# Both modulation chunks of a tile group in front of its products, in the V/K stage of a hybrid decoder step

## The chip, the core and the metric

One core of a Trainium2 chip runs the whole kernel in one launch. The metric is the device time in microseconds (us) of a launch. Six kinds of work go on side by side: TensorE (PE, matmuls; PEld is its weight load), VectorE (DVE), ScalarE (ACT), GpSimd (POOL), and SyncE (SP), which here only issues the DMAs of one long weight stream. Each engine works through its own list of instructions in the order in which they are written; semaphores make one engine wait for another.

## What is computed

One layer of a decoder over 320 tokens (256 of a prompt, 64 of eight sampled sequences). The part that matters here is the modulation and the input projection:

```
m = silu(c) @ w_ada + b_ada            # (9 rows) x 2048 x (6 * 2048), split into shift, scale, gate, ...
h = rms_norm(x, g_pre) * (1.0 + scale) + shift
z = h @ w_in                           # 2048 -> 4096
q, k, v, u = split(z)
```

Attention over prompt and cache, a pooling mixer, an output projection and a squared-ReLU MLP (2048 to 8192 and back) follow, with the same kind of modulation; they are not touched.

## The kernel before

**The stream.** All large weights come as one stream of 544/2 = 272 chunks of 1 MB, laid out on the host in the order of use. SP loads chunk n into buffer `raw[n % 4]` in two halves of 512 KB (L342), in order, and waits for each chunk until the one four places ahead of it in the stream has been used up (`slot_used`, L339). So never more than four chunks are in the chip's memory or on their way.

**Two kinds of chunks.** A *product chunk* is split into two parts before use, so that products come out at float32 accuracy: ACT rounds each half into `w_hi` (L390, it needs the half landed and the product two tile groups back finished), DVE forms the rest `w_lo` (L782). When both rests are made the buffer is free. TensorE then takes three products for each piece (`w_hi` by `h_hi`, `w_hi` by `h_lo`, `w_lo` by `h_hi`). A *modulation chunk* (`ada_chunk`, L1492) is read by TensorE straight from the buffer, four matmuls of 9 columns by 512, two passes each; its buffer is free when TensorE has read it.

**The V/K stage** (L1594 to L1622) goes over four quarters g of the input channels, since a quarter of `h` can only be formed when the modulation of that quarter is there. Each quarter has four tile groups j of four 128-wide output tiles, one for each of four PSUM banks. In a tile group TensorE issues 48 products: halves h = 0, 1 of the chunk, in each two tiles i of 12 products. Each tile waits for its `w_lo` half and for its bank (`bank_free`). After a tile DVE adds the bank to the running sum (`sum_tiles`, L857), which frees the bank for the next tile group.

In the stream three chunks belong to each tile group: its two modulation chunks and its product chunk, in this order (`DENSE_ADA = [[0, 1, 3, 4], [6, 7, 9, 10]]`, `DENSE = [2, 5, 8, 11]`, places in the 12 chunks of a quarter). The two modulation chunks that stand ahead of tile group j in the stream are read by `first_ada(g, use, j)` and `second_ada(g, use, j)`. Four modulation chunks make a block; after it ACT copies the result (L384), TensorE turns it (`ada_turn`, four transposes at L1525) and DVE adds it up (L761, L764). In group j = 3 this leads on to the next quarter's `h` (L827, L420, L809).

**Order on VectorE in a tile group**, which matters below: first both halves of the *next* group's `w_lo`, and only then the four sums of the present group, the first of which frees bank 0 for the next group:

```
                lo_half(*nxt, 0)
                if j < 3:
                    lo_half(*nxt, 1)
                    sum_tiles(g, j, 0)
                sum_tiles(g, j, 1)
```

For j = 3 the first two sums come ahead of the next group's `w_lo`. ACT takes both halves of the next group's `w_hi`, then, for even j, copies a modulation block.

After the stage the Q product follows (`fill_half`, L1538), then transposes of V (L1656) that alternate between two banks, which ACT empties (L481) after it has rounded the next product chunk and copied a bank (L458).

Of the kernel before, what the change touches and what calls it, by code (L numbers as in the profile page):

```python
# [102 lines left out]
def decoder_step(nc, stream, x_cm, c_cm, kc, vc, table_pg, state_cm, w_pool, bias, gains, lam4, trig, consts,  # L103
# [159 lines left out]
    def use_of(use, off):  # L263
        return off % 4, use + off // 4
# [5 lines left out]
    def quarter_use(g):  # L270
        return 2 + 3 * g
# [45 lines left out]
    def first_chunk(c):  # L317

        return FFN_C4, ffn_use(0), FIRST[c], c
# [15 lines left out]
    @block.sync  # L335
    def _(sp):
        with sp.Fori(0, STREAM // 4) as i:
            for s in range(4):
                sp.wait_ge(slot_used[s], 2 * i + 2)  # L339
                for h in range(2):  # L340
                    half = slice(h * 1024, (h + 1) * 1024)
                    sp.dma_start(raw[s][:, half], stream[ds(4 * i + s, 1), :, half].rearrange("a p n -> p (a n)")).then_inc(  # L342
                        raw_loaded[s][h], 16)
        for n, (_, first, end) in enumerate(PIECES):
            wait_piece(sp, n)
            sp.dma_start(y_out[:, first:end, :], x[:, first:end, :]).then_inc(y_stored, 16)
        sp.wait_ge(y_stored, 16 * len(PIECES))
# [3 lines left out]
    def _(act):  # L351
# [99 lines left out]
        def evac_fill(f):  # L451

            c4, _, _, j = fill(f)
            wait_chunk(act, c4, j)
            if f < 8:
                if f:
                    act.wait_ge(roped, 2 * f)
                freed(act.activation(rope[0][:, :], bank[j % 2][:, 0:T], ACT.Copy), j)  # L458
                return
            n, tile = f - 8, U_ORDER[f - 8]  # L460
            if n == 0:
                act.wait_ge(hist_set, 1)
            act.activation(u_p[:, tile, HIST:UP], bank[j % 2][:, 0:NP_], ACT.Copy)
            freed(act.activation(u_s[:, tile, HIST * SEQS:US], bank[j % 2][:, NP_:T], ACT.Copy), j)

            act.wait_ge(bank_free[j % 2], 2 * c4 + (BANK_LEAD + j // 2 + 2))
            act.dma_start(poolp_out[:, tile, :], u_p[:, tile, NP_:UP]).then_inc(pool_stored[n], 16)
            act.dma_start(pools_out[:, tile, :], u_s[:, tile, STEPS * SEQS:US]).then_inc(pool_stored[n], 16)
# [57 lines left out]
        for pr in range(4):  # L526
# [16 lines left out]
            if pr == 3:  # L543
                c4, _, _, j = fill(15)
                act.wait_ge(half_free, 8 * c4 + 2 * j + 5)
                act.dma_start(pool_w[:, :, :, :], w_pool).then_inc(poolw_loaded, 16)
                attn_hi(slice(0, 4), slice(0, NP_), 2)
# [921 lines left out]
    def _(pe):  # L1469
# [22 lines left out]
        def ada_chunk(nb, use, off, a):  # L1492

            slot, u = use_of(use, off)
            if a == 0:
                pe.wait_ge(ada_copied, nb + 1)
            for kk in range(4):
                if kk % 2 == 0:
                    pe.wait_ge(raw_loaded[slot][kk // 2], 16 * (u + 1))
                last = pe.matmul(ADA[32 * kk:32 * kk + NSEQ, :], silu_c[:, 4 * a + kk, :],  # L1500
                                 raw[slot][:, kk * 512:(kk + 1) * 512], start=(a == 0), stop=(a == 3))
            last.then_inc(slot_used[slot], 2)
# [17 lines left out]
        def ada_turn(nb):  # L1520

            pe.wait_ge(ada_copied, nb + 2)
            pe.wait_ge(mod_done, nb + 1)
            for t in range(4):
                last = pe.transpose(MODT[:, t * P:(t + 1) * P], ada_rows[:, t * P:(t + 1) * P], ident)  # L1525
            last.then_inc(sel_done, 1)
# [54 lines left out]
        def first_ada(g, use, pair):  # L1581


            ada_chunk(2 + 2 * g + pair // 2, use, DENSE_ADA[pair // 2][2 * (pair % 2)], 2 * (pair % 2))

        def second_ada(g, use, pair):

            a = 2 * (pair % 2) + 1
            ada_chunk(2 + 2 * g + pair // 2, use, DENSE_ADA[pair // 2][a], a)
# [4 lines left out]
        with pe.Fori(0, QUARTERS) as g:  # L1594
            use = quarter_use(g)
            for j in range(4):
                if j:
                    second_ada(g, use, j)
                else:
                    pe.wait_ge(h_ready, g + 1)  # L1600
                slot, u = use_of(use, DENSE[j])
                for h in range(2):
                    pe.wait_ge(slot_used[slot], 2 * u + (3 + h))
                    q = 2 * (j % 2) + h
                    for i in range(2):
                        pe.wait_ge(bank_free[2 * h + i], 4 * g + (j + 1))
                        for k in range(4):
                            for n, (w, v) in enumerate(((w_hi, h_hi), (w_hi, h_lo), (w_lo, h_hi))):
                                last = pe.matmul(QUARTER_BANKS[2 * h + i][:, 0:T], w[q][:, (4 * i + k) * P:(4 * i + k + 1) * P],  # L1609
                                                 v[:, ds(4 * g + k, 1), :].rearrange("p a t -> p (a t)"),  # L1610
                                                 start=(k == 0 and n == 0), stop=(k == 3 and n == 2))
                        last.then_inc(half_free if i else first_done, 1)
                        if j == 3 and h == 0 and i == 0:
                            ada_turn(3 + 2 * g)
                        if j == 3 and h == 1 and i == 0:
                            second_ada(g + 1, use + 3, 0)
                    if h == 0 and j < 3:
                        first_ada(g, use, j + 1)
                    elif h == 0:
                        first_ada(g + 1, use + 3, 0)  # L1620
                if j == 1:
                    ada_turn(2 + 2 * g)  # L1622

        def fill_half(f, h):

            def chunk_of(nb, use, place, a):
                if nb < PARTED:
                    ada_chunk(nb, use, place, a)
                else:
                    k = 4 * (nb - PARTED) + a  # L1630
                    ada_part_chunk(0, use, place, k, k == 0)

            c4, use, off, j = fill(f)
            adas, done = fill_ada(f)
            if h == 0:
                for nb, place, a in adas[-1:] if f else []:
                    chunk_of(nb, use, place, a)
            product_half(c4, use, off, j, h, h_hi, h_lo, h_wait)
            if h == 0 and f + 1 < 8:
                nb, place, a = fill_ada(f + 1)[0][0]  # L1640
                chunk_of(nb, fill(f + 1)[1], place, a)
            if h == 1 and done is not None and done < PARTED:
                ada_turn(done)
# [104 lines left out]
        for pr in range(4):  # L1748
# [24 lines left out]
            for par in range(2):  # L1773
                pe.wait_ge(v_loaded[par], 32 * (pr + 1))
                for t in range(2):
                    cols = slice((2 * t + par) * P, (2 * t + par + 1) * P)
                    for part in range(PAGES + 1):
                        for j in range(4):
                            h = 4 * t + j
# [90 lines left out]
        for c in range(4):  # L1870
            c4, use, off, j = first_chunk(c)
# [202 lines left out]
```

## Time and profile before

| | us |
|---|---|
| median of 3 runs | 1496.23 (1493.62 to 1498.73) |
| the profiled execution: device time | 1494.64 |
| the profiled execution: span of the trace | 1493.0 |
| PE busy in the span | 1446.6 (97%) |
| DVE, ACT, POOL busy | 799.7, 517.5, 102.9 |
| one pass of the V/K stage (a quarter), four in all | 38.42 to 38.78 |

The span runs from the first to the last instruction in the trace; the device time has 1.6 us more around it. The V/K products begin at 43.7 us and the Q products at 198.7 us of the span.

### The profile page before, as it was taken

Reading aid. Unit: us, or ns where it says so; the run is one execution under the profiler, and the core shown is the slowest. Engines: PE = TensorE matmul, PEld = TensorE weight load, DVE = VectorE, ACT = ScalarE, POOL = GpSimd, SP = SyncE. Lnnn points to the kernel's source line nnn. Section 1 sums busy time; section 2 is a strip of 40 time slices with the busy share of each in tenths; the row PEclk is TensorE's granted clock in tenths of the full one; section 3 lists DMA queues with packets and bytes.
Section 4 is the critical chain, followed back from the end, with each engine's and each line's share of the span. In section 5 each row is a group of like instructions: output and inputs, shape, how many; then the busy total and the mean of one; then the engine's idle time right before and its main releaser. Section 6 shows DMA issues by size and latency. Waiting matters only on the chain.

```text
span 1493.0 us, 26969 instructions
## 1 busy us (share of the span) xinstructions
PE 1446.6 (97%) x10274; PEld 1313.3 (88%) x10274; DVE 799.7 (54%) x1258; ACT 517.5 (35%) x733; POOL 102.9 (7%) x177
## 2 busy tenths in 40 slices
PE   5999999999899998999999999999999999999996
PEld 1777777778588877999998999999999999999996
DVE  2655558856756568665334444333554344445554
ACT  2222233434456445333322333332333232333331
POOL 1000000067410000000000000000000000000002
PEclk9999999999999999999999999999999999999998
DMA  9999988889687777444445544445544444444431
GB/s 366 345 326 323 325 305 318 284 308 360 226 321 257 258 256 248 141 152 158 143 160 200 176 160 148 147 162 185 192 158 144 157 151 141 143 155 152 141 113 71
DMA packets 87880, 316.40 MB, mean 212 GB/s; under 512 B 12176, under 2 KB 12432, under 8 KB 87168
## 3 DMA queue, kind: packets, MB, share of 16 engines
q1 hardware_dynamic: 79200, 287.87, 56.1%
q0 software_dynamic: 5216, 22.51, 4.1%
q10 hardware_dynamic: 3392, 5.01, 0.9%
q8 instruction: 51, 0.84, 0.2%
q14 instruction: 21, 0.17, 0.0%
HBM read 309.56 MB, written 5.80 MB: 211 GB/s over the span
## 4 chain that ended last, share of the span: by engine, by line
PE 83%; DMA 6%; DVE 3%; POOL 2%; issue 2%; ACT 2%; POOLq 1%; SPq 0%; DVEq 0%; ACTq 0%
PE bank L1538 69%; PE bank L1609 7%; DMA raw<-in_stream 4%; PE bank L1500 3%; PE bank L1515 2%; DMA k_pages<-in_kc 1%; DMA pools_out<-u 1%; DMA pool_w<-in_w_pool 1%; ACT w_hi L390 1%; DVE w_lo L782 1%; PE bank L1861 1%; POOLq L1377 0%; POOL win L1396 0%; POOL win L1398 0%; ACT pair L639 0%
## 5 line engine op out<-in xcount | busy, mean ns | idle before, releaser
L390 ACT ACTIVATE w_hi<-raw 128x1024 fp32r<-128x1024 f32 x352 | 361.8, 1054 | 352.8 <-PE bank L1538 232.8
L782 DVE TENSOR_TENSOR w_lo<-raw,w_hi 128x1024 fp32r<-128x1024 f32 x352 | 419.6, 1225 | 117.1 <-ACT w_hi L390 114.9
L1538 PE MATMUL bank<-m_hi,w_hi 128*128 128x320 f32 x1280 | 397.4, 310 | 1.0 <-issue 0.6
L1538 PE MATMUL bank<-m_hi,w_lo 128*128 128x320 f32 x1280 | 395.5, 309 | 0.0
L1538 PE MATMUL bank<-m_lo,w_hi 128*128 128x320 f32 x1280 | 395.5, 309 | 0.0
L1538 PE MATMUL bank<-h_hi,w_hi 128*128 128x320 f32 x1216 | 379.2, 312 | 0.0
L1538 PE MATMUL bank<-h_hi,w_lo 128*128 128x320 f32 x1216 | 375.7, 309 | 0.0
L1538 PE MATMUL bank<-h_lo,w_hi 128*128 128x320 f32 x1216 | 375.7, 309 | 0.0
L1538 PEld LDWEIGHTS bank<-m_hi,w_hi 128*128 128x128 f32 x1280 | 240.3, 188 | 15.0 <-issue 15.0
L1538 PEld LDWEIGHTS bank<-h_hi,w_hi 128*128 128x128 f32 x1216 | 228.2, 188 | 23.2 <-issue 23.2
L1538 PEld LDWEIGHTS bank<-m_lo,w_hi 128*128 128x128 f32 x1280 | 240.3, 188 | 0.0
L1538 PEld LDWEIGHTS bank<-m_hi,w_lo 128*128 128x128 f32 x1280 | 240.3, 188 | 0.0
L1538 PEld LDWEIGHTS bank<-h_lo,w_hi 128*128 128x128 f32 x1216 | 228.3, 188 | 0.0
L1538 PEld LDWEIGHTS bank<-h_hi,w_lo 128*128 128x128 f32 x1216 | 228.3, 188 | 0.0
L1244 DVE TENSOR_TENSOR relu<-relu 128x320 f32<-128x320 f32 x62 | 30.5, 492 | 191.5 <-ACT relu L672 191.5
L672 ACT ACTIVATE relu<-bank 128x320 f32<-128x320 f32 x60 | 26.2, 437 | 292.4 <-PE bank L1538 292.4
L1259 DVE TENSOR_TENSOR back<-bank,back 128x320 f32 (+1 forms) x48 | 23.6, 491 | 171.7 <-PE bank L1538 171.7
L1609 PE MATMUL bank<-h_hi,w_hi 128*128 x256 | 83.0, 324 | 1.4 <-DVE v_cm L857 0.6
L1609 PE MATMUL bank<-h_hi,w_lo 128*128 x256 | 79.1, 309 | 0.0
L1609 PE MATMUL bank<-h_lo,w_hi 128*128 x256 | 79.0, 309 | 0.0
L1609 PEld LDWEIGHTS bank<-h_hi,w_hi 128*128 128x128 f32 x256 | 48.0, 188 | 29.4 <-issue 24.2
L1464 POOL TENSOR_TENSOR back<-back,rstd 128x640 f32<-128x640 f32 (+1 forms) x3 | 3.9, 1314 | 938.1 <-ACT rstd L715 938.1
(237 smaller groups left out, 1095.3 us busy)
## 6 DMA issues: line engine op xcount, KB each, us to landing
raw<-in_stream SPq DMA_DIRECT2D x544, 512.0 KB, 5.0
k_pages<-in_kc POOLq DMA_DIRECT2D x16, 512.0 KB, 9.3
v_pages<-in_vc POOLq DMA_DIRECT2D x16, 512.0 KB, 6.9
x<-in_x_cm ACTq DMA_DIRECT2D x1, 2560.0 KB, 12.2
x<-in_x_cm POOLq DMA_DIRECT2D x1, 2560.0 KB, 10.8
v_out<-v_cm POOLq DMA_DIRECT2D x1, 1280.0 KB, 9.5
k_out<-back POOLq DMA_DIRECT2D x1, 1280.0 KB, 10.2
y_out<-x SPq DMA_DIRECT2D x2, 640.0 KB, 3.0
```

Of the source, the lines that this page charges most:

```text
L390: act.activation(w_hi[2 * (j % 2) + h][:, :], raw[slot][:, h * 1024:(h + 1) * 1024], ACT.Copy).then_inc(hi_ready, 1)
L672: freed(act.activation(relu[j % 2][:, :], bank[j % 2][:, 0:T], ACT.Relu), j)
L782: dve.tensor_tensor(w_lo[q][:, :], raw[slot][:, h * 1024:(h + 1) * 1024], w_hi[q][:, :], ALU.subtract).then_inc(slot_used[slot], 1)
L1244: mine.then(dve.tensor_tensor(relu2[j % 2][:, :], up, up, ALU.mult))
L1259: dve.tensor_tensor(tile, bank[j % 2][:, 0:T], tile, ALU.add).then_inc(bank_free[j % 2], 1)
L1464: mine.then(pool.tensor_tensor(part, part, rstd[:, :].unsqueeze(1).to_broadcast([P, end - first, T]), ALU.mult))
L1500: last = pe.matmul(ADA[32 * kk:32 * kk + NSEQ, :], silu_c[:, 4 * a + kk, :], raw[slot][:, kk * 512:(kk + 1) * 512], start=(a == 0), stop=( ...
L1515: last = pe.matmul(ADA[32 * g:32 * g + NSEQ, :], silu_c[:, a, :], raw[slot][:, g * 512:(g + 1) * 512], start=start, stop=(a == KT - 1))
L1538: last = pe.matmul(bank[j % 2][:, 0:T], w[q][:, k * P:(k + 1) * P], v[:, 8 * h + k, :], start=(h == 0 and k == 0 and n == 0), stop=(h == 1 ...
L1609: last = pe.matmul(QUARTER_BANKS[2 * h + i][:, 0:T], w[q][:, (4 * i + k) * P:(4 * i + k + 1) * P], v[:, ds(4 * g + k, 1), :].rearrange("p ...
L1861: last = pe.matmul(FIRST_BANKS[i][:, 0:T], w[q][:, at_k:at_k + P], v[:, 4 * c + k, :], start=(c == 0 and k == 0 and n == 0), stop=(c == 3 ...
```

## The change

The first of the two modulation chunks of a tile group used to stand in the middle of the tile group before, between its two halves; it now stands in front of its own tile group, next to the second. At the end of a quarter, the two chunks of the next quarter's first group stood inside the last group's products; they now stand behind all of them. The chunks, the products, the stream and the lists of the other engines are the same.

```diff
             for j in range(4):
                 if j:
+                    first_ada(g, use, j)
                     second_ada(g, use, j)
                 else:
                     pe.wait_ge(h_ready, g + 1)
@@
                         last.then_inc(half_free if i else first_done, 1)
                         if j == 3 and h == 0 and i == 0:
                             ada_turn(3 + 2 * g)
-                        if j == 3 and h == 1 and i == 0:
-                            second_ada(g + 1, use + 3, 0)
-                    if h == 0 and j < 3:
-                        first_ada(g, use, j + 1)
-                    elif h == 0:
-                        first_ada(g + 1, use + 3, 0)
                 if j == 1:
                     ada_turn(2 + 2 * g)
+                elif j == 3:
+                    first_ada(g + 1, use + 3, 0)
+                    second_ada(g + 1, use + 3, 0)
```

On TensorE, from the last product of half 0 of group 0 to the first product of group 1. In the names, `raw_52` is buffer 3 and `raw_49` buffer 0, `w_hi_53` and `w_hi_54` are the halves of group 0's chunk, `w_hi_55` is the first half of group 1's. Before:

```order
L1609 MATMUL bank<-h_hi,w_lo_57 128x320
L1499 ISA
L1500 MATMUL bank<-raw_52,silu_c 9x512 x4
L1603 REGISTER_ALU
L1609 MATMUL bank<-h_hi,w_hi_54 128x320
...
L1609 MATMUL bank<-h_hi,w_lo_58 128x320
L1499 ISA
L1500 MATMUL bank<-raw_49,silu_c 9x512 x4
L1603 ISA
L1609 MATMUL bank<-h_hi,w_hi_55 128x320
```

After the change, the same stretch of TensorE's list:

```order
L1610 MATMUL bank<-h_hi,w_lo_57 128x320
L1604 REGISTER_ALU
L1610 MATMUL bank<-h_hi,w_hi_54 128x320
...
L1610 MATMUL bank<-h_hi,w_lo_58 128x320
L1499 ISA
L1500 MATMUL bank<-raw_52,silu_c 9x512 x4
L1499 ISA
L1500 MATMUL bank<-raw_49,silu_c 9x512 x4
L1604 ISA
L1610 MATMUL bank<-h_hi,w_hi_55 128x320
```

The chunk in `raw_52` has moved back over the 24 products of half 1; the chunk in `raw_49` keeps its place.

On TensorE at the end of a quarter, group 3 (halves in `w_hi_55` and `w_hi_56`), before:

```order
L1609 MATMUL bank<-h_hi,w_lo_59 128x320
L1496 ISA
L1499 ISA
L1500 MATMUL bank<-raw_49,silu_c 9x512 x4
L1609 MATMUL bank<-h_hi,w_hi_56 128x320
...
L1609 MATMUL bank<-h_hi,w_lo_60 128x320
L1500 MATMUL bank<-raw_50,silu_c 9x512 x4
L1609 MATMUL bank<-h_hi,w_hi_56 128x320
...
L1594 COMPARE_AND_BRANCH
```

After the change:

```order
L1610 MATMUL bank<-h_hi,w_lo_59 128x320
L1610 MATMUL bank<-h_hi,w_hi_56 128x320
...
L1610 MATMUL bank<-h_hi,w_lo_60 128x320
L1496 ISA
L1499 ISA
L1500 MATMUL bank<-raw_49,silu_c 9x512 x4
L1500 MATMUL bank<-raw_50,silu_c 9x512 x4
L1594 REGISTER_ALU
L1594 COMPARE_AND_BRANCH
```

The chunk in `raw_49` has moved back over 24 products, the one in `raw_50` over 12.

## Rows read from the trace of the kernel before

**Rows 1.** The page: busy time, clock and DMA in 40 slices, chain.

```profile
PE 1446.6 (97%) x10274; PEld 1313.3 (88%) x10274; DVE 799.7 (54%) x1258; ACT 517.5 (35%) x733; POOL 102.9 (7%) x177
PEclk9999999999999999999999999999999999999998
DMA  9999988889687777444445544445544444444431
PE 83%; DMA 6%; DVE 3%; POOL 2%; issue 2%; ACT 2%; POOLq 1%; SPq 0%; DVEq 0%; ACTq 0%
```

**Rows 2.** Busy time by windows, second and fourth pass of the stage.

```profile
81.04:119.66 38.62, 38.48 (x269) 29.99 (x265) 21.59 (x33) 10.40 (x12) 1.43 (x2) 1.00 0.94 325
158.44:196.86 38.42, 38.42 (x269) 29.98 (x265) 19.21 (x31) 10.26 (x11) 0.00 (x0) 1.00 0.95 327
```

**Rows 3.** Waits of SP, 43 to 200 us: us in total, times, longest.

```profile
SPq L342 <- PE bank L1500: 91.1, 32, 4.1
```

**Rows 4.** Waits of ACT, 80 to 199 us, same columns.

```profile
ACT w_hi L390 <- DMA raw<-in_stream: 58.5, 20, 7.7
```

**Rows 5.** The chain in order of time, 40 to 200 us: start, us, what.

```profile
53.18 0.49 DVE v_cm L857
...
53.81 3.76 PE bank L1609 x24
...
62.26 0.44 PE bank L1525 x4
...
81.11 5.50 PE bank L1609 x36
86.61 0.97 PE bank L1500 x8
...
198.88 1.17 PE bank L1538 x8
```

**Rows 6.** Timeline of PE: two chunks in a row, and one alone.

```profile
27.26 1.99 PE L1500 MATMUL bank<-raw,silu_c 128*9 128x512 f32 x16
...
86.54 1.04 PE L1500 MATMUL bank<-raw,silu_c 128*9 128x512 f32 x8
```

**Rows 7.** Timeline of SP behind that single chunk.

```profile
87.79 0.33 SPq L342 DMA_DIRECT2D raw<-in_stream  x1
```

**Rows 8.** The chain in order of time, 100 to 115 us.

```profile
102.81 5.92 DMA raw<-in_stream
...
108.83 1.07 ACT w_hi L390
...
111.07 0.49 DVE back L857
111.60 2.02 PE bank L1609 x12
```

**Rows 9.** Three bursts, then a single chunk: issues (first to last), issue to landing.

```profile
L342 SPq DMA_DIRECT2D raw<-in_stream x4: 333/348/636, 53.4 to 55.0; - x4
DMA to landing us min/median/max: 5.0/6.6/7.6
...
L342 SPq DMA_DIRECT2D raw<-in_stream x4: 332/332/451, 92.5 to 94.1; - x4
DMA to landing us min/median/max: 4.9/6.0/7.1
...
L342 SPq DMA_DIRECT2D raw<-in_stream x4: 333/333/725, 189.1 to 190.7; - x4
DMA to landing us min/median/max: 4.6/5.7/6.8
...
L342 SPq DMA_DIRECT2D raw<-in_stream x2: 333/333/333, 87.8 to 88.3; - x2
DMA to landing us min/median/max: 6.2/6.5/6.9
```

**Rows 10.** The chain in order of time, behind the stage.

```profile
207.13 0.44 ACT rope L458
```

## The prediction

> **What bounds the kernel now.** I began with the page: TensorE is busy 97% of the span at full clock, and the chain that ended last is 83% PE and 6% DMA [rows 1]. So time comes from instructions on TensorE, or from making it wait. The DMA row shows where it might have to: the engines are nearly full over the first 200 us or so, half full later [rows 1]. By windows, a pass of the V/K stage takes 38.42 to 38.62 us with TensorE busy in all of it, or all but 0.14, and with DMA at 94% and 95% [rows 2]. Two things are near their limit there. TensorE is the one that binds.
>
> How near the other is, the waits tell. SP waits 32 times, 91 us in all, for TensorE to give back a buffer that held a modulation chunk (L1500) [rows 3]: the stream isn't limited by its rate but by when buffers come free. ACT waits 58.5 us for halves to land, up to 7.7 us at a time [rows 4]: each product chunk is rounded as soon as it lands. Whatever makes product chunks land later moves `w_hi`, `w_lo` and the sums behind them. The last thing to read is how much of that delay TensorE would feel.
>
> **The gain: fewer switches.** In the chain, 36 products without a break take 5.50 us and 12 more about 1.76 (a third of 5.50 is 1.83, with the slow first one), so 48 take 7.26 [rows 5]. A single chunk between products takes 0.97 to 0.98. Before, a tile group is 24 + chunk + 24 + chunk; 24 products are 3.71 (3.76 behind a stall) [rows 5]: 2 x 3.71 + 2 x 0.98 = 9.38 us. Two chunks in a row took 1.99 us where one takes 1.04, so the second starts 0.95 behind the first [rows 6]. After: 7.26 + 0.95 + 0.98 = 9.19. That is 0.19 us for a pair and 3.0 us for the 16 pairs, if nothing else moved. Groups 1 and 3 have a turn of 0.44 more [rows 5]: 9.63. The turn isn't moved, nor is any instruction of DVE, ACT, POOL or SP.
>
> **The cost: product chunks are asked for later, in a denser burst.** A chunk in the stream is issued when the one four places ahead is used up. The product chunk of group j + 2 waits for the *second* modulation chunk of group j + 1, the chunk ahead of it waits for the *first*. Before, the first was read in the middle of group j, and its successor was on its way half a group earlier; the product chunk then had the queue nearly to itself. After, both are read behind group j's 48 products, and three chunks go out together: modulation, product, modulation. Let S be the start of group j's products behind a stall, j odd (with a turn).
>
> - S to the first chunk of the pair: 7.26 + 0.05 (start behind a stall) + 0.44 = 7.75 us.
> - Chunk start to the issue of its successor: 86.61 in the chain to 87.79, 1.18 us [rows 5, 7]. So the burst starts at S + 8.93.
> - From there to the landing of the fourth half, which is the product chunk's second. Before, two chunks also go out close together (another place in the order, the same sizes). The row gives it: 92.5 to 94.1 us for the issues and 7.1 us more to the last landing, 8.7 us from the first issue; the slowest is 55.0 + 7.6 - 53.4 = 9.2, the fastest 190.7 + 6.8 - 189.1 = 8.4 [rows 9]. Eight bursts in the stage have this shape, six of them between 8.5 and 8.9. In those an earlier chunk is still on its way: its halves, issued at 87.8 and 88.3, take up to 6.9 us and so land until 95.2, behind the burst's start at 92.5 [rows 9]. After the change the burst before starts some 10 us earlier and is nearly gone. I take 8.5, nearer the fast end.
> - From that landing to the next products. It is in the chain once in full: landed at 102.81 + 5.92 = 108.73, rounded by ACT from 108.83, `w_lo` behind it, then the sum at 111.07 that frees bank 0, and products at 111.60: 2.87 us [rows 8]. The sum stands behind both `w_lo` halves in DVE's list, so a late second half holds bank 0 although the bank has long been ready. DVE has nothing else to do then: it is busy 21.6 of 38.6 us [rows 2].
>
> Together S to the start of group j + 2: 8.93 + 8.5 + 2.87 = 20.30 us. Without any wait two groups take 9.19 + 9.63 = 18.82. **So TensorE stalls about 1.5 us in every second group**, ahead of groups 1 and 3. The even groups start 9.63 behind an odd one, and their own chain (from the even group before, without a turn: 19.8 us) is met by then, as two groups now take 20.30. At the end of a quarter the next quarter's `h` is made over the same DVE; a few tenths late there go into the stall of the group behind.
>
> **The sum.** The first stall, ahead of group 1 of the first quarter, is there now: the sum at 53.18 lets products go at 53.81 [rows 5]. Its chunk is issued before the stage, so this start stays. From 53.81 to the Q products at 198.88 [rows 5] is 145.07 us. After: seven steps of 20.30 from there to group 3 of the last quarter, and its own 9.63 + 0.05: 142.1 + 9.68 = 151.78. That is 6.7 us more, the 3.0 us of the gain and the short stalls of before already in it.
>
> Behind the stage one wait gets longer. The second Q chunk is the product chunk of the last burst, which starts 0.75 us ahead of the Q products (1.93 for the pair less 1.18). It lands at 8.5 - 0.75 = 7.75 behind their start, and rounding takes until 7.75 + 0.10 + 1.07 = 8.9 (both terms in [rows 8]). ACT takes the bank and the transposed V (L458, L481) only after that, now at 207.13, 8.25 behind the start [rows 10]. TensorE waits for these copies, so 0.7 to 0.8 us is added. Nothing later absorbs it: attention is fed from here. Sum: 6.7 + 0.8 = **7.5 us slower**, 1502.1 for the profiled execution's 1494.64, and 1503.7 on the median of the runs, which lies 1.6 above that execution.
>
> **A page that says otherwise.** No half of the fastest burst takes less than 4.6 us from issue to landing, and the fourth lands 8.4 us behind the burst's start [rows 9]. The Trainium skill, "DMA: Bandwidth & Descriptors", in the part on fixed and variable cost, gives about 2.0 us fixed and the bytes at 436 GB/s for a transfer; by an estimate from that page four halves would land 6.8 us behind the burst's start. By the page there would be no stall, by the rows there is one.
>
> **The rivals.**
> - *The stalls don't come* (8 in 100). Bursts land by 7.0 us, so two groups take 18.82 us: 7 x 18.82 + 9.68 - 145.07 = -3.7 us, 1492.5. For it: the page above, and the new bursts begin on a nearly empty queue. Against it: the fastest of the eight took 8.4. This one is on the other side of no change; zero is crossed where bursts land in 7.5 us.
> - *Shorter stalls* (13 in 100). Landings at 7.6 to 8.1 us, or more of the loss hidden at the ends: 0 to 4.5 us slower, 1498. For it: the bursts of before carry over a backlog. Against it: none of eight was that fast.
> - *Longer stalls* (14 in 100). Six halves at once, not four, and each burst like the slowest, 9.2 us: steps of 21.0, 7 x 21.0 + 9.68 - 145.07 = 11.6, and 1.5 behind the stage: 13 us, 1509. That every burst is so slow is unlikely; with 8.8 us it is 10 us.
> - *Nothing happens, since the order on TensorE didn't bind* (1 in 100): rows 3 show that these very chunks release the stream.
> - My forecast, 64 in 100: 4.5 to 10 us, 1500.7 to 1506.2.
>
> **How the numbers follow.** About 0.3% of the time, 4.5 us, is what the runs can tell from no change. Faster by more needs more than the whole gain without a stall, which is 3.7: 2 in 100, for a pair that saves more than the rows say. Within: most of the first rival, the second and the fourth, 20. Slower: the forecast and the longer stalls, 78. The range leaves out the first rival and the far part of the third and takes in the upper part of the second: 1498.0 to 1508.5. Each 0.1 us in the time of a burst is worth 0.8 us in the sum, and that is the term with the widest bounds.
>
> **What the profile of the changed kernel would show.** The pairs as sixteen matmul records in one row, about 1.99 us. Passes of about 40.6 us, where 38.4 to 38.8 stand now, TensorE idle some 3 us in each, in two gaps of about 1.5 us that end with DVE's sum (L857) ahead of groups 1 and 3. Issues of the stream in threes, first issue to the fourth landing about 8.5 us. The clock stays full. The later stages have their old lengths. It would be wrong if the waits for L857 stay at a few tenths (then the landing was mis-sized), if ACT waits for TensorE rather than for landings, or if the loss sits at the end of each quarter, where `h` is made, rather than ahead of groups 1 and 3.

## The result, and the profile after

The changed kernel took 1506.5 us (median of 12 runs, 1498.5 to 1511.1), the kernel before 1496.5 us beside it (12 runs). The ratio is 1.0050, with a 95% interval of 1.0034 to 1.0066: slower by 7.5 us, 5.1 to 9.9. The two medians lie 10.0 us apart; the ratio with its interval is what the text goes by. The profiled execution has a span of 1501.1 us, where [rows 1] came from one of 1493.0.

On the page of the changed kernel TensorE has lost 2 us of busy time, and DMA's share of the chain has grown:

```profile
PE 1444.6 (96%) x10274; PEld 1316.3 (88%) x10274; DVE 798.0 (53%) x1258; ACT 517.7 (34%) x733; POOL 102.4 (7%) x177
...
PE 81%; DMA 9%; DVE 4%; ACT 2%; issue 2%; SPq 1%; POOL 1%; POOLq 0%; DVEq 0%; ACTq 0%
```

So the work on TensorE became cheaper and the waits longer. Windows put both into the stage. For the kernel before (first the stretch that the prediction sums over, from the first product of group 1 of the first quarter to the first Q product; then from there to the first chunk of the output projection, number 104 of the stream; then the rest):

```profile
53.81:198.72 144.91, 144.63 (x992) 112.76 (x993) 78.28 (x119) 39.26 (x41) 4.43 (x7) 1.00 0.94 323
198.72:427.24 228.52, 219.96 (x1942) 171.72 (x1941) 154.06 (x327) 93.34 (x194) 74.47 (x139) 1.00 0.84 304
427.24:1492.95 1065.71, 1046.31 (x7136) 1013.75 (x7135) 545.74 (x769) 369.01 (x481) 15.06 (x21) 0.99 0.50 169
```

and for the changed kernel:

```profile
53.64:204.31 150.67, 140.22 (x992) 114.23 (x992) 79.69 (x121) 39.57 (x40) 4.46 (x7) 1.00 0.88 313
204.31:435.57 231.26, 222.89 (x1944) 173.55 (x1941) 150.28 (x324) 93.17 (x194) 73.97 (x139) 0.99 0.84 302
435.57:1501.11 1065.54, 1046.28 (x7136) 1013.72 (x7135) 546.37 (x770) 369.04 (x481) 15.05 (x21) 0.99 0.50 169
```

Read the second and third number of each row, time and TensorE's busy time. In the stage TensorE is busy 4.4 us less (144.63 to 140.22): that is the gain. It idles 10.2 us more (the difference of the two numbers, 0.28 before and 10.45 after): that is the cost. The stretch is 5.8 us longer. From Q to the output projection another 2.7 us are lost, which the experiments below look at; the rest is as it was.

The waits of TensorE from 43 to 215 us, a little more than the stretch, in the changed kernel (us in total, times, longest). Most are for a sum of DVE, the others for a `w_lo`:

```profile
PE bank L1610 <- DVE v_cm L857: 5.5, 7, 1.3
PE bank L1610 <- DVE back L857: 3.8, 4, 1.5
PE bank L1610 <- DVE w_lo L782: 2.6, 4, 0.9
```

SP's waits (43 to 207 us), where [rows 3] had 91.1 us in 32 waits, a buffer at a time. Now there are half as many, 6.3 us long in the mean where they had 2.8, since the buffers come back in pairs:

```profile
SPq L342 <- PE bank L1500: 100.1, 16, 7.5
```

One step of the new rhythm in the chain in order of time (start, us, what), from group 3 of the first quarter to group 1 of the second and on to group 3:

```profile
76.10 5.27 PE bank L1610 x36
81.38 1.02 PE bank L1500 x8
...
82.56 0.33 SPq L342
...
84.13 7.14 DMA raw<-in_stream
91.38 1.07 ACT w_hi L390
...
93.61 0.49 DVE v_cm L857
...
94.25 7.28 PE bank L1610 x48
...
104.71 6.76 DMA raw<-in_stream
111.57 1.07 ACT w_hi L390
...
113.81 0.49 DVE back L857
...
114.34 2.03 PE bank L1610 x12
```

The first chunk of the pair starts at 81.38, its buffer's successor is issued at 82.56 (1.18 later), the product chunk is complete at 91.27, and 2.98 us later, at 94.25, the products start; the next one of the kind is at 114.34, 20.09 on. TensorE's list isn't in this chain from 82.4 to 94.25. It works on group 0 of the quarter in this time, and it waits twice, ahead of group 0 and ahead of group 1 (in brackets the idle time and what ended it):

```profile
84.12 0.41 PE L1610 MATMUL bank<-h_hi,w_hi 128*128 x1 [0.92 <-DVE w_lo L782]
...
94.25 0.38 PE L1610 MATMUL bank<-h_hi,w_hi 128*128 x1 [0.98 <-DVE v_cm L857]
```

### The profile page after: what moved, and what is told of

The parts are those of the page before. It is cut to its first block, busy times and chain, and to the rows that moved or that the text cites. A ratio compares the mean times of both kernels' runs of the same rounds, so it can differ in the third digit from the quotient of the medians.

```text
span 1501.1 us, 26969 instructions
## 1 busy us (share of the span) xinstructions
PE 1444.6 (96%) x10274; PEld 1316.3 (88%) x10274; DVE 798.0 (53%) x1258; ACT 517.7 (34%) x733; POOL 102.4 (7%) x177
## 4 chain that ended last, share of the span: by engine, by line
PE 81%; DMA 9%; DVE 4%; ACT 2%; issue 2%; SPq 1%; POOL 1%; POOLq 0%; DVEq 0%; ACTq 0%
PE bank L1538 70%; DMA raw<-in_stream 6%; PE bank L1610 4%; PE bank L1515 2%; PE bank L1500 1%; ACT w_hi L390 1%; SPq L342 1%; DVE w_lo L782 1%; DMA v_pages<-in_vc 1%; DMA pools_out<-u 1%; PE bank L1782 1%; DMA k_pages<-in_kc 1%; PE bank L1859 1%; ACT pair L639 0%; PE bank L1742 0%
```

## The experiments

Each kernel was timed beside the kernel before on the same chip. The whole run varies by several us from execution to execution, so each is also read by its *stretch*, which has 144.91 us before, as above. "Sums first" in a name means that DVE takes the first two sums of a group between the two `w_lo` halves of the next. Group 1 starts at 52.9 to 53.9 us in all of them.

| kernel | stretch, us | Q to chunk 104, us | ratio to before, 95% interval |
|---|---|---|---|
| before | 144.91, again 146.22 | 228.52, 230.73 | 1.0004 (0.9988 to 1.0020) |
| changed | 150.67, 153.72, 154.19 | 231.26, 227.10, 230.53 | 1.0050, 1.0007, 1.0042 |
| pair in the middle (24 products) | 140.55 | 231.78 | 0.9966 (0.9947 to 0.9984) |
| pair behind 36 products | 143.59 | 230.99 | 0.9979 (0.9958 to 1.0000) |
| before, late release | 153.26 | 230.59 | 1.0061 (1.0037 to 1.0086) |
| changed, sums first | 147.87 | 230.75 | 0.9993 (0.9974 to 1.0011) |
| before, sums first | 146.06 | 233.01 | 0.9985 (0.9961 to 1.0009) |
| change but for the last pair | 149.57 | 232.58 | 1.0031 (1.0010 to 1.0052) |
| pair in the middle, sums first | 140.54, 140.51 | 229.92, 234.71 | 0.9938, 0.9961 |

**The pair in the middle.** Both chunks stand together, behind half 0 of the group before:

```diff
-                if j:
-                    second_ada(g, use, j)
-                else:
+                if j == 0:
                     pe.wait_ge(h_ready, g + 1)
...
-                        if j == 3 and h == 1 and i == 0:
-                            second_ada(g + 1, use + 3, 0)
                     if h == 0 and j < 3:
                         first_ada(g, use, j + 1)
+                        second_ada(g, use, j + 1)
                     elif h == 0:
                         first_ada(g + 1, use + 3, 0)
+                        second_ada(g + 1, use + 3, 0)
```

> Both modulation chunks of the next group stand together, but in the middle of a group's products instead of behind them. Theory A (the loss comes from how late the buffers are given back, the gain from adjacency): the burst now starts half a group earlier, no stall, and the gain of 0.19 us for a pair is kept: from the start of group 1 to the Q products 141 to 142 us where before has 145.1 and the changed kernel 150.7, and 3 to 4 us less in all than before. Rival B (two chunks in a row cost something of themselves, by the bank or the queue they share): as slow as the changed kernel, 150 us.

The windows row of the stretch:

```profile
53.64:194.19 140.55, 140.35 (x992) 114.21 (x993) 78.96 (x119) 38.44 (x40) 4.43 (x7) 1.00 0.96 333
```

TensorE idles 0.2 us in it, and 10.45 in the changed kernel, at the same busy time: 140.35 and 140.22. So standing together costs nothing and gives the whole gain; rival B falls. The chain runs through TensorE alone here (other parts left out):

```profile
94.86 1.83 PE bank L1500 x16
96.69 3.72 PE bank L1607 x24
100.41 0.44 PE bank L1525 x4
```

The pair takes 1.83 us in the chain. Two single ones took 2 x 0.97 to 0.98. That is 0.12 us for each of the 15 pairs in the stretch, 1.8 of the 4.4 us; the rest must be in the products behind each chunk, where a break now comes once and not twice (24 and 24 take 2 x 3.71, 48 take 7.23).

**The pair behind 36 products.** A size between (the calls at the other places are taken out):

```diff
+                        if h == 1 and i == 0:
+                            nxt = (g, use, j + 1) if j < 3 else (g + 1, use + 3, 0)
+                            first_ada(*nxt)
+                            second_ada(*nxt)
```

> Both chunks stand together behind 36 of a group's 48 products (24 in e1_pair_middle, 48 in the changed kernel). Theory A: the burst starts 5.5 + 1.2 us behind a group's start, and 8.4 + 2.9 us later the group after next could start: 18.0 us, under the 18.8 that two groups take without a wait. So no stall and the whole gain: 140.5 to 142 us from group 1 to Q, as in e1_pair_middle. Rival E (each product that a chunk is moved back costs its share, in proportion): half way between 140.6 and 150.7 us, 145.6.

```profile
53.83:197.42 143.59, 141.08 (x992) 114.25 (x993) 78.38 (x119) 39.27 (x40) 4.45 (x7) 1.00 0.93 327
```

24, 36 and 48 products give 140.55, 143.59 and 150.7 to 154.2. That isn't in proportion, but it isn't free either, as theory A had it; both missed. The slack of 0.8 us was reckoned with bursts of 8.4 us. Behind the start of the stretch TensorE waited twice for a sum of DVE, 0.4 us at 101.91 and 1.6 at 169.21, and once for a `w_lo`, 0.3 at 82.45. The worst in the chain:

```profile
155.59 0.33 SPq L342
...
157.16 9.16 DMA raw<-in_stream
166.34 1.07 ACT w_hi L390
167.44 1.23 DVE w_lo L782
168.66 0.41 DVE v_cm L857
...
169.21 5.51 PE bank L1607 x36
```

From 155.59 to 166.32 this burst took 10.7 us, not 8.4. The pair is at the edge there: most groups have no wait, and a slow burst gives one.

**Late release alone.** Every matmul stays where the kernel before has it. The first chunk of a pair no longer signals that it is used up; the last product but one of the group does it (`held_place(j)` is that chunk's buffer):

```diff
-            last.then_inc(slot_used[slot], 2)
+            if not hold:
+                last.then_inc(slot_used[slot], 2)
...
+                                if (h, i, k, n) == (1, 1, 3, 1):
+                                    last.then_inc(slot_used[held_place(j)], 2)
```

> The order of the kernel before, chunk for chunk; only the signal that the first chunk of a pair is used up is given late, by the last product but one of the group, and not behind the chunk itself. Theory A: the stream is as late as in the changed kernel, without the gain of adjacency: two groups take 20.0 to 20.4 us, 149.5 to 152 us from group 1 to Q, 5 to 7 us slower than before. Rival B or any other that blames the place of the matmuls on TensorE: as before, 145 us.

```profile
53.86:207.12 153.26, 145.11 (x993) 112.79 (x993) 78.25 (x119) 39.43 (x41) 4.45 (x7) 1.00 0.86 307
```

TensorE's busy time is that of before (145.11 beside 144.63), its idle time is 8.15 us: the cost without the gain. The stretch is 1.3 us above the 152 that were expected at most, and the whole run is 9 us slower (ratio 1.0061), where 5 to 7 were expected. It waits for the same thing as in the changed kernel (waits of TensorE in the stage):

```profile
PE bank L1613 <- DVE v_cm L857: 8.4, 8, 1.7
```

With the first experiment this settles the cause. The order of matmuls on TensorE doesn't cost; the time at which the first chunk's buffer is given back does.

**DVE's sums between the two halves.** In the changed kernel:

```diff
                 if j < 3:
-                    lo_half(*nxt, 1)
                     sum_tiles(g, j, 0)
+                    lo_half(*nxt, 1)
```

> The changed kernel, but DVE takes the first two sums of a group (which free banks 0 and 1) between the two w_lo halves of the next group, not behind both. Theory A (what waits at the end of the chain is bank 0, held by the sum behind the second w_lo half): the next group starts on its first half, some 1.7 us earlier, so the 1.35 us stalls go but for 0 to 0.3 us: 141.5 to 143.5 us from group 1 to Q, 3 us less than before. Rival C (the landing of the whole chunk, or the rate of the stream, is what TensorE waits for): the stalls stay above 1 us and the stretch takes 149 us or more.

```profile
53.09:200.96 147.87, 140.13 (x997) 114.26 (x993) 78.08 (x121) 39.58 (x41) 4.45 (x7) 1.00 0.90 319
```

Neither theory's number. The stretch is 2.8 to 6.3 us shorter than the changed kernel's three, but 7.7 us of idle time stay. The waits show where (TensorE, the same stage):

```profile
PE bank L1610 <- DVE w_lo L782: 5.2, 3, 1.8
PE bank L1610 <- DVE back L857: 1.6, 3, 0.7
PE bank L1610 <- DVE v_cm L857: 0.8, 2, 0.6
```

The bank is no longer what is late. Three waits of 1.7 to 1.8 us are for `w_lo` at the turn from one quarter to the next. The chain of one of them begins at the late product chunk of group 3:

```profile
102.58 6.18 DMA raw<-in_stream
...
108.85 1.07 ACT w_hi L390
...
115.80 0.31 DVE mod L761
...
116.69 1.70 DVE normed L827
...
118.55 1.28 ACT h_hi L420
...
121.48 1.23 DVE w_lo L782
...
122.95 7.30 PE bank L1610 x48
```

DVE does its work in order: `w_lo` of group 3, the sums, then all that makes the next quarter's `h`, then `w_lo` of its first group. A product chunk that lands late pushes the whole row. In the changed kernel the same three waits are there, but of 0.92, 0.60 and 0.62 us: that fits a TensorE which the stall ahead of group 3 had already held back. Take that stall away and the wait at the turn gets longer. So the bank explains the waits that end with a sum (L857), and what is behind both kinds is still the late landing.

**The same order of DVE in the kernel before.**

> The kernel before with the same order of DVE. Theory A: only the short stalls of before can go, 145.1 becomes 144 to 144.5 us, within 1.5 us of before in all. A gain of 3 us or more would mean that this order was worth something of its own.

146.06 us, where 144 to 144.5 were expected, and a ratio of 0.9985 that can't be told from 1. The two profiles of the kernel before have 144.91 and 146.22. No gain of this order by itself is seen.

**The change but for the last pair of a quarter.** The two chunks for the next quarter's first group stay inside group 3, as before; the others stand as in the changed kernel.

> The change for the groups 1 to 3 of a quarter alone; the two chunks of the next quarter's first group stay inside the last group, as before. Theory A: the burst that brings the product chunk of group 1 starts early again, so the stalls ahead of group 1 go and those ahead of group 3 (four of them, 1.35 us each) stay: 147 to 148 us from group 1 to Q, 2 to 3 us slower than before. Rival D (the loss sits at the end of a quarter, where the next h is made): close to before, 145 us or less.

```profile
53.81:203.38 149.57, 142.12 (x992) 113.97 (x993) 78.21 (x119) 39.80 (x40) 4.43 (x7) 1.00 0.88 317
```

149.57 was outside of both expectations. The mistake was mine, in the bookkeeping: there are two chains, odd groups to odd groups and even to even. With the odd one released at the end of a quarter, the even one binds. The waits moved with it: the long ones, 1.25 to 1.29 us, are all ahead of group 2, at 104.63, 145.06 and 184.19, and the steps from one even group to the next, 84.64 to 104.63 to 124.94 to 145.06, take 20.0 to 20.3 us. The prediction had 19.8 us for this chain, hidden behind the odd one. Rival D, the end of the quarter as the seat of the loss, isn't supported either: putting that place back gave 1.1 to 4.6 us, by which of the changed kernel's three profiles it is set beside, and the stretch stays 3.4 to 4.7 us longer than before.

**The changed kernel and the kernel before again, and the best one.** The pair in the middle together with the sums between the halves:

> e1_pair_middle with DVE's order of e2_after_sum_first. Theory A: nothing waits in the stage any more but its first group, so the order of DVE is worth nothing: 140.0 to 140.8 us from group 1 to Q, the time of e1_pair_middle within 0.2%. If DVE's order were worth something of its own it would be under 139.5.

> The pair in the middle with DVE's sums between the halves, a second time: 0.3 to 0.5% faster than before (4.4 us in the stage), 140.5 us from group 1 to Q again. The 0.6% of its first comparison would be more than its stage explains.

```profile
53.42:193.96 140.54, 140.29 (x995) 114.14 (x994) 78.32 (x119) 38.53 (x40) 4.45 (x7) 1.00 0.97 339
```

140.54 and 140.51 us, as with the middle alone (140.55): where TensorE doesn't wait for late landings, DVE's order is worth nothing, as expected. Against before the two comparisons gave 0.9938 (0.9917 to 0.9959), 0.3% from the 0.9966 of the middle alone where 0.2% was expected, and 0.9961 (0.9940 to 0.9983). This version, or the pair in the middle alone (0.9966), beats both kernels; the stage explains 4.4 to 5.7 us of it, 0.3 to 0.4%.

> The changed kernel once more, beside the others on one chip: 0.4 to 0.6% slower than before, 150 to 151.5 us from group 1 to Q. It also tells whether the 2.5 us that its first profile lost in attention come with the change (then they are here again) or with the run (then the stretch from the Q products to the output projection differs from the first profile by a few us).

> The changed kernel a third time, beside the kernel before against itself. Two comparisons gave 1.0050 and 1.0007. By the stage alone (6 to 9 us more) it is 0.4 to 0.6% slower: theory F, with the second comparison low by chance or by its chip. If some mechanism of the changed kernel gives time back in attention (rival G), it is 0.1% again and the part behind the stage is 214 us or less again.

> The kernel before against itself: what the comparison gives for no change, and a second profile of it. Ratio within 0.2% of 1; 144.5 to 145.5 us from group 1 to Q if no window at half clock falls into it. From the Q products to the output projection its first profile took 215.4 us and the other nine 213.9 to 219.9. Theory F (that part varies from execution to execution, whatever the stage before it did): it is somewhere in that range here. Rival G (a late stage is partly made up for there): it stays at the low end, 215 us.

The changed kernel lost in its stage each time: 150.67, 153.72 and 154.19 us, 152.9 in the mean, beside 145.6 for before; 7.3 us. (The second and third are above the 150 to 151.5 that were expected, and the second profile of the kernel before, 146.22, is above its 145.5.) As a whole it was slower by 0.50%, by 0.07% (0.9988 to 1.0026) and by 0.42% (1.0022 to 1.0062). The second doesn't fit the stage. Its profile, though, lost 8.8 us in the stage and had 227.10 us from Q to chunk 104, the shortest of thirteen:

```profile
53.84:207.56 153.72, 141.69 (x992) 115.79 (x992) 79.39 (x121) 39.47 (x40) 4.42 (x7) 0.99 0.86 306
207.56:434.66 227.10, 220.15 (x1944) 171.89 (x1941) 151.51 (x325) 93.11 (x194) 74.38 (x139) 1.00 0.85 308
```

That part runs from 227.1 to 234.7 us over all profiles; the longest (234.71) belongs to the fastest kernel in the stage:

```profile
193.39:428.10 234.71, 223.11 (x1942) 173.56 (x1941) 151.86 (x326) 92.70 (x193) 72.52 (x139) 0.98 0.81 294
```

What it goes with is TensorE's granted clock in it (the first of the last three numbers of a row). The mean is 1.00 where it took 227.10 and 228.52 us, 0.99 in the nine profiles that took 229.92 to 232.58, and 0.98 where it took 233.01 and 234.71. In three of the slower ones TensorE also waits once for a page of the cache, 3.4 us in the first profile of the changed kernel, 3.9 in the third and 4.5 in the one above; in the two at 1.00 its longest wait there is 1.6 and 1.4 us. The third profile of the changed kernel has 230.53 beside 230.73 of before. So the 2.7 us that the first profile lost there aren't the change's, and rival G, time given back in attention, isn't needed.

The clock also accounts for most of the comparison that came out at 0.07%. The ten runs of the changed kernel had a mean granted clock of 0.9958 over the whole run, the 31 of the kernel before beside them 0.9935; in the third comparison they were alike, 0.9946 and 0.9947. Runs of one clock compare as the stage says: at 0.995, five of the changed kernel took 1501.2 us in the mean and six of the kernel before 1496.1; at 0.996, three took 1500.5 and three 1494.9. That is 5.1 and 5.6 us, 0.34% and 0.38%. Why those ten runs got the higher clock isn't known.

## Why the prediction was right

The forecast was 1503.7 us (1498.0 to 1508.5) and 7.5 us slower. Measured were 1506.5 and 7.5 us slower by the ratio, 10.0 by the medians. The mechanism is the one that was written: a later release, a later burst, a late bank. That the ratio agrees to 0.1 us is luck, since terms of the sum were off both ways. Step by step:

- **The burst** was taken at 8.5 us from its start to the landing of the product chunk. In the first profile of the changed kernel the seven that stand ahead of groups 1 and 3 took 7.7 to 8.8, 8.4 in the mean. Two of them, issues and then issue to landing (84.1 + 7.1 - 82.6 = 8.6; 124.8 + 6.2 - 123.3 = 7.7):

```profile
L342 SPq DMA_DIRECT2D raw<-in_stream x4: 332/333/333, 82.6 to 84.1; - x4
...
DMA to landing us min/median/max: 4.0/5.6/7.1
...
L342 SPq DMA_DIRECT2D raw<-in_stream x4: 332/333/333, 123.3 to 124.8; - x4
...
DMA to landing us min/median/max: 3.8/5.0/6.2
```

- **The emptier queue.** The first half of such a burst lands 3.8 to 4.2 us behind its issue, where [rows 9] had 4.6 to 5.0: that agrees with the reason for choosing the fast end.
- **The step** of two groups was 20.30 us; seven of them took 53.64 to 194.81, 20.17 in the mean. But the stalls don't sit ahead of groups 1 and 3 alone, as was written. In the stretch, 6.4 us of them stand ahead of these groups, seven waits of 0.4 to 1.5 us, all ended by a sum of DVE. Another 4.1 us stand ahead of groups 2 and 0, six waits of 0.3 to 0.9 us; three of those, ahead of group 0, end with `w_lo`.
- **The gain** was mis-sized: 3.0 us foreseen for 16 pairs, 0.19 each; the stretch holds 15 pairs and TensorE's busy time fell by 4.4, 0.29 each. The term was the pair: two chunks in a row were taken from [rows 6] with 0.95 between them, 1.93 us with the second, and cost 1.83 in the chain. Being in the shadow of the stalls, it hardly changed the sum; it matters for the version with the pair in the middle.
- **The sum over the stretch** was 6.7 us; it came to 5.8 in the first pair of profiles and 7.3 between the mean of three and the mean of two.
- **Behind the stage** 0.7 to 0.8 us were foreseen at the copy of V. In the changed kernel that copy is at 212.83, 8.5 us behind the first Q product, where [rows 10] give 8.25: 0.2 us at most. The last burst took 7.3 us to land behind the Q start, not 7.75. That term was too large, and the noise of that part is larger still.
- **The even chain** was named at 19.8 us and hidden. It wasn't hidden: from group 0 at 84.12 to those at 124.52 and 164.28 the changed kernel takes 20.0 us for two groups, with waits ahead of the even groups. It took 20.0 to 20.3 us when it was laid bare. The prediction had no row for it, and this step of it was wrong; as the odd chain took as long, the sum didn't suffer.
- **The Trainium skill's page "DMA: Bandwidth & Descriptors"** (fixed and variable cost), by the estimate made from it, would have had no stall. Here the row decided, and the trace doesn't agree with the estimate: four halves of 512 KB landed 7.7 to 8.8 us behind the first issue, beside 6.8. This doesn't contradict the page, which gives its fit for one DMA on the GpSimd path; here four go out from SP, and their issues alone are 1.6 us apart, which the estimate leaves out.

## What to carry to other kernels

An instruction that reads a streamed buffer is also the signal that orders a later transfer; before it is moved, count from its new place to the last consumer of what it asks for (here 1.2 + 8.4 + 2.9 us), and compare with the work between. Reckon with the slow bursts, not the usual one: a slack of 0.8 us was not enough when one took 10.7. Two readers of a stream may well stand together for what a switch costs, but together at the early place. An in-order engine that makes the next operands before it frees the present bank passes a late landing on to a bank that is long ready; taking away that one wait shows the next chain, so look for all chains that start at the late transfer before you choose the cure.

## What wasn't expected of the hardware

The landing of a burst varies more than the rest of the stage. From the first issue to the fourth landing the seven bursts above took 7.7 to 8.8 us, and one 10.7 with the pair behind 36 products. With the pair in the middle, where DMA is busy 96% of the stretch, fifteen took 9.0 to 11.1, and TensorE waited for none of them; these are asked for early enough. The stretch of the changed kernel came out at 150.7 to 154.2 us, while without waits for landings it was 140.55, 140.54 and 140.51. How much of the changed kernel's spread is the landings wasn't worked out.

A stall of 2.05 us at 144.7 us in the second profile of the changed kernel was followed by a lower clock: the window from 140 to 160 us has a mean granted clock of 0.91, that is the lower level of 1.2 GHz for part of it, where the stage as a whole has 1.00 in the other profiles:

```profile
140.00:160.00 20.00, 17.95 (x120) 14.55 (x119) 10.38 (x17) 4.84 (x5) 0.71 (x1) 0.91 0.76 271
```

The stall alone doesn't explain it. In the same profile TensorE idled 2.07 us ahead of the products at 85.60, also behind 1.9 us of modulation matmuls, and 1.96 us ahead of those at 178.20, and the granted clock stayed at 1.00 in both places. What made the difference isn't shown.
